# Attention with three banks for row maxima and one for outputs; GLA output tiles stored from ScalarE

### What does this kernel compute?

```python
def one_block(qi):
    s = jnp.einsum('bqhgd,bkhd->bhgqk', qi.astype(F32), k.astype(F32))
    p = jax.nn.softmax(s, axis=-1)
    return jnp.einsum('bhgqk,bkhd->bqhgd', p, v.astype(F32))
...
# gla_chunked, per chunk of 64 rows
a = jnp.where(mask, jnp.einsum('bnihd,bnjhd->bnhij', q_t, k_t), 0.0)
o_intra = jnp.einsum('bnhij,bnjhv->bnihv', a, v)
...
o_inter = jnp.einsum('bnihd,bnhdv->bnihv', q_t, s_prev)
return (o_intra + o_inter).reshape(B, T, H, DV), s_fin
...
# mixer
o_gla = rms_norm(o_f + o_b[:, ::-1], gla_g).astype(h.dtype)
o_gla = (o_gla * jax.nn.silu(og...))
out = jnp.concatenate([o_gla, o_att], axis=-1) @ w_out
```

### Which lines change?

FOLDED goes from two steps in nine to one, so GpSimd makes one pre-addition a unit and VectorE one addition more. The row maxima's banks go from two to three and the output banks from two to one; the chunk products, formerly in the idle output bank, now take a bank of the ring of three, and their sum is made at the head of VectorE's next step. In a unit's last step TensorE makes both value products early, in the first step of the next unit after everything else, where they wait for the earlier unit's outputs to be summed. In the GLA outputs ScalarE stores its tile itself, and SyncE loads the keys first, waiting for the scores that used the buffer and not for the outputs.

```diff
--- before.py
+++ after.py
@@ -673,7 +673,7 @@
     PLAN = [3, 2, 1, 2, 2, 3, 3, 0, 0]
     PLAN_FIRST = [3, 2, 1, 2, 2, 3, 3, 2, 0]
     AHEAD = 2
-    FOLDED = (2, 6)
+    FOLDED = (4,)
     BANKS = 3
     ADDS = 2 * NS - len(FOLDED)
 
@@ -711,9 +711,9 @@
         mod = ph.sb("mod", [P, 2, QUART])
         ada_w = g.ada_w.rearrange("l (k p) n -> p (l k) n", p=P)
         p_s = [ph.ps(f"p_s{i}") for i in range(BANKS)]
-        p_r = [ph.ps("p_r0"), ph.ps("p_r1")]
+        p_r = [ph.ps(f"p_r{i}") for i in range(3)]
         p_sum = ph.ps("p_sum")
-        p_o = [ph.ps("p_o0"), ph.ps("p_o1")]
+        p_o = ph.ps("p_o")
 
         ORDER = list(range(28)) + [32, 28, 33, 29, 34, 30, 35, 31]
 
@@ -749,25 +749,25 @@
 
 
             def __init__(self):
-                self.chunk, self.slots, self.ahead = None, [None] * SLOTS_P, iter([])
-                self.index, self.fin, self.ready, self.out, self.store, self.summed, self.done, self.ring = 1, None, None, None, None, None, [None, None, None], [None, None]
+                self.chunk, self.part, self.slots, self.ahead = None, None, [None] * SLOTS_P, iter([])
+                self.index, self.fin, self.ready, self.out, self.store, self.summed, self.done, self.ring = 1, None, None, None, None, None, [None, None, None], [None] * len(p_r)
             def item(self, sem, count):
 
-                bank, before = self.index % 2, self.ring[0]
+                bank, before = self.index % len(p_r), self.ring[0]
                 self.index += 1
-                self.ring = [self.ring[1], (sem, count)]
+                self.ring = self.ring[1:] + [(sem, count)]
                 return p_r[bank], before
 
             def pieces(self, n):
                 return [(v, i, self.item(s.mx, v.p0 + (i + 1))) for v, i in islice(self.ahead, n)]
 
-            def step(self, e, j, v, n, turn, load=None):
+            def step(self, e, j, v, n, turn, load=None, chunk=None):
 
 
 
                 S = Names()
                 S.now = (e, j) if e is not None else None
-                S.load, S.chunk, S.after = load, None, None
+                S.load, S.chunk, S.after = load, chunk, None
                 S.sum, S.val, S.fin, S.summed, S.reuse = self.done[2], self.done[0], None, self.summed, self.slots[0]
                 if self.chunk is not None and S.val is not None and S.val[0].n == self.chunk[0] + 1 and S.val[1] == 0:
                     S.after, self.chunk = self.chunk[1], None
@@ -777,6 +777,10 @@
                 if self.fin is not None:
                     S.fin = (self.fin, self.item(s.rec, self.fin.n + 1))
                 S.max = self.pieces(n) if e is not None else []
+                S.part = None
+                if chunk is not None and j == CHUNK_STEP:
+                    S.part = (chunk, self.item(s.mod, chunk[0] * 2 + (chunk[1] + 1)))
+                S.sent, self.part = self.part, S.part
                 S.store = self.store
                 self.store, self.out, self.ready = self.out, self.ready, self.fin
                 self.fin = S.val[0] if S.val is not None and S.val[1] == S.val[0].nds - 1 else None
@@ -790,8 +794,7 @@
                 for j in range(e.nds):
                     last = j == e.nds - 1
                     n = AHEAD if last else (PLAN if e.n else PLAN_FIRST)[j]
-                    S = self.step(e, j, v, n, v is not None and last, load if j == 0 else None)
-                    S.chunk = chunk
+                    S = self.step(e, j, v, n, v is not None and last, load if j == 0 else None, chunk)
                     yield S
                 if chunk is not None:
                     self.chunk = (e.n, chunk)
@@ -923,14 +926,12 @@
                         if i == 0:
                             pe.wait_ge(s.lo, b.g0 + (j + 1))
                             if j == 0:
-                                wait(pe, s.osum, b.n - 1)
-                                if S.after is not None:
-                                    pe.wait_ge(s.mod, S.after[0] * 2 + (S.after[1] + 1))
+                                wait(pe, s.osum, b.n)
                         sl = b.step_no[j] % SLOTS_P
                         v = g.vals[:, (b.kt0 + 2 * j + i) * KVH + b.kv, :]
                         cols = slice(i * ROW, (i + 1) * ROW)
-                        pe.matmul(p_o[b.par][:, :], v, thi[:, sl, cols], start=j == 0 and i == 0, stop=False)
-                        last = pe.matmul(p_o[b.par][:, :], v, tlo[:, sl, cols], start=False, stop=j == b.nds - 1 and i == 1)
+                        pe.matmul(p_o[:, :], v, thi[:, sl, cols], start=j == 0 and i == 0, stop=False)
+                        last = pe.matmul(p_o[:, :], v, tlo[:, sl, cols], start=False, stop=j == b.nds - 1 and i == 1)
                         if i == 1:
                             last.then_inc(s.pv, 1)
 
@@ -952,28 +953,39 @@
                         for h in range(G4):
                             last = pe.matmul(bank[:, h:h + 1], sums[:, b.par, h * P:(h + 1) * P], ones[:, 0:1], start=True, stop=True)
                         last.then_inc(s.ls, 1)
-                    if S.val:
+                    begins = S.val and S.val[1] == 0
+                    ends = S.val and not begins and S.val[1] == S.val[0].nds - 1
+                    if S.val and not begins:
                         values(0)
+                    if ends:
+                        values(1)
                     if pieces:
                         piece(*pieces.pop(0))
                     if S.now:
                         scores(1)
-                    if len(pieces) > 1:
-                        piece(*pieces.pop(0))
-                    if S.val:
+                    if begins:
+                        for p in pieces:
+                            piece(*p)
+                        values(0)
                         values(1)
-                    for p in pieces:
-                        piece(*p)
-                    if S.chunk is not None and S.now[1] == CHUNK_STEP:
-
-                        (e, j), (c, half) = S.now, S.chunk
-                        wait(pe, s.osum, e.n)
+                    else:
+                        if len(pieces) > 1:
+                            piece(*pieces.pop(0))
+                        if S.val and not ends:
+                            values(1)
+                        for p in pieces:
+                            piece(*p)
+                    if S.part is not None:
+
+                        (c, half), (bank, before) = S.part
+                        if before:
+                            pe.wait_ge(*before)
                         pe.wait_ge(s.aw, c * 16 + 16)
                         pe.wait_ge(s.cpad, 1)
                         for k in range(KC):
                             for q in range(4):
                                 col = half * HALF + q * QUART
-                                last = pe.matmul(p_o[1 - e.par][q * COLS:(q + 1) * COLS, 0:QUART], cpad[:, k, :], aw[:, k, col:col + QUART],
+                                last = pe.matmul(bank[q * COLS:(q + 1) * COLS, 0:QUART], cpad[:, k, :], aw[:, k, col:col + QUART],
                                                  start=k == 0, stop=k == KC - 1)
                         last.then_inc(s.chunk, 1)
 
@@ -1001,7 +1013,7 @@
                         b = S.fin[0]
                         act.wait_ge(s.pv, b.g0 + b.nds)
                         wait(act, s.osum, b.n)
-                        act.activation(osb[:, :], p_o[b.par][HD:P, :], ACT.Copy).then_inc(s.osb, 1)
+                        act.activation(osb[:, :], p_o[HD:P, :], ACT.Copy).then_inc(s.osb, 1)
                     if S.store:
                         b = S.store
                         act.wait_ge(s.oo, b.n + 1)
@@ -1078,6 +1090,11 @@
                         dve.tensor_tensor(p_sum[:, :], p_sum[:, :], half, ALU.add).then_inc(s.sum, 1)
 
                 def step(S):
+                    if S.sent is not None:
+                        (c, half), (bank, _) = S.sent
+                        dve.wait_ge(s.chunk, c * 2 + (half + 1))
+                        dve.wait_ge(s.adab, c * 32 + 32)
+                        dve.tensor_tensor(mod[:, half, :], bank[:, 0:QUART], adab[:, half, :], ALU.add).then_inc(s.mod, 1)
                     for p in S.early:
                         piece(*p)
                     if S.turn_sums:
@@ -1090,7 +1107,7 @@
                         b, (bank, _) = S.fin
                         dve.wait_ge(s.osb, b.n + 1)
                         wait(dve, s.oo, b.n - 1)
-                        ov = p_o[b.par][0:HD, :].rearrange("p (n e q) -> p n e q", e=2, q=P)
+                        ov = p_o[0:HD, :].rearrange("p (n e q) -> p n e q", e=2, q=P)
                         sv = osb[:, :].rearrange("p (n e q) -> p n e q", e=2, q=P)
                         for e in range(2):
                             last = dve.tensor_tensor(osum[e * HD:(e + 1) * HD, b.par], ov[:, :, e, :], sv[:, :, e, :], ALU.add)
@@ -1109,11 +1126,6 @@
```

(17 more changed lines are left out.)

### What does the profiler show before the change?

One profiled execution on the slowest core, in us unless ns is written; L12 is line 12 of the kernel. 1 busy time (PEld: TensorE's weight loads), 2 busy tenths in 40 slices (PEclk: granted clock), 3 DMA queues, 4 the chain that ended last, 5 costly groups with the idle time before them and its releaser, 6 DMA issues. The chain is left out here.

```text
span 3332.5 us, 48435 instructions
## 1 busy us (share of the span) xinstructions
PE 3163.3 (95%) x18066; PEld 2767.8 (83%) x18066; DVE 2377.7 (71%) x3263; ACT 1712.5 (51%) x2475; POOL 1718.4 (52%) x918
## 2 busy tenths in 40 slices
PE   6999999999997999998899799999999999999998
PEld 5986777777775997878688699999999999788886
DVE  4888999999996774349533688889888887223367
ACT  5867888888887784211344444443443333211122
POOL 2658999999997111101023377767766774000001
PEclk8999999999998999999999899999999999999999
DMA  6432101111111344338566577757785775554576
GB/s 223 163 122 79 49 22 50 45 51 45 47 33 58 135 150 134 113 117 259 168 214 196 168 243 231 239 161 227 228 257 155 222 220 158 213 188 178 180 262 220
DMA packets 434297, 518.42 MB, mean 156 GB/s; under 512 B 39712, under 2 KB 325328, under 8 KB 434064
## 3 DMA queue, kind: packets, MB, share of 16 engines
q1 hardware_dynamic: 387600, 414.46, 39.1%
q10 hardware_dynamic: 43440, 91.07, 7.9%
q0 software_dynamic: 3024, 9.80, 0.7%
HBM read 341.62 MB, written 173.64 MB: 155 GB/s over the span
## 5 line engine op out<-in xcount | busy, mean ns | idle before, releaser
L867 POOL TENSOR_TENSOR att_tlo<-att_prob,att_thi 128x1024 fp32r<-128x1024 f32 x292 | 694.3, 2403 | 41.7 <-ACT att_thi L1024 40.9
L168 PE MATMUL fu_p<-fu_hhi,fu_whi 128*128 128x384 f32 x1848 | 620.2, 336 | 24.9 <-PEq L113 17.3
L170 PE MATMUL fu_p<-fu_hhi,fu_wlo 128*128 128x384 f32 x1848 | 619.1, 335 | 0.0
L169 PE MATMUL fu_p<-fu_hlo,fu_whi 128*128 128x384 f32 x1848 | 619.1, 335 | 0.0
L1019 ACT ACTIVATE att_prob<-att_p_s 128x512 f32<-128x512 f32 x584 | 340.2, 591 | 88.4 <-PE att_p_s L919 81.2
L168 PEld LDWEIGHTS fu_p<-fu_hhi,fu_whi 128*128 128x128 f32 x1848 | 348.2, 188 | 27.3 <-issue 17.7
L1051 DVE TENSOR_REDUCE att_mx<-att_p_r 128x1 f32<-128x512 f32 x496 | 331.0, 684 | 33.4 <-PE att_p_r L882 32.3
L169 PEld LDWEIGHTS fu_p<-fu_hlo,fu_whi 128*128 128x128 f32 x1848 | 348.4, 189 | 0.0
L170 PEld LDWEIGHTS fu_p<-fu_hhi,fu_wlo 128*128 128x128 f32 x1848 | 348.2, 188 | 0.0
L1024 ACT ACTIVATE att_thi<-att_prob 128x1024 fp32r<-128x1024 f32 x292 | 309.7, 1061 | 9.3
L1866 POOL TENSOR_TENSOR fu_wsum<-fu_ws 128x1024 f32<-128x1024 f32 x66 | 182.7, 2768 | 237.0 <-DMA fu_ws<-in_w_ffn_dram 174.7
(11 more groups left out here) (371 smaller groups left out, 8027.4 us busy)
## 6 DMA issues: line engine op xcount, KB each, us to landing
fu_ws<-in_w_ffn_dram SPq DMA_DIRECT2D x132, 512.0 KB, 8.4
gated_d<-fu_out SPq DMA_DIRECT2D x99, 448.0 KB, 5.9
fd_src<-gated_d SPq DMA_DIRECT2D x63, 704.0 KB, 4.1
second_d<-fu_hs ACTq DMA_DIRECT2D x77, 512.0 KB, 3.3
fu_hs<-in_w_ffn_dram ACTq DMA_DIRECT2D x121, 256.0 KB, 4.3
fd_second<-second_d SPq DMA_DIRECT2D x40, 512.0 KB, 5.8
fd_w<-second_d SPq DMA_DIRECT2D x37, 512.0 KB, 5.3
ga_h<-hT_d SPq DMA_DIRECT2D x36, 512.0 KB, 4.2
```

The costliest lines, as they stand in the source:

```text
L168: pe.matmul(out, ah, bh, start=first, stop=False)
L169: pe.matmul(out, ah, bl, start=False, stop=False)
L170: return pe.matmul(out, al, bh, start=False, stop=last)
L867: pool.tensor_tensor(tlo[:, sl, :], prob[:, sl, :], thi[:, sl, :].bitcast(F32), ALU.subtract).then_inc(s.lo, 1)
```

### How fast was the old version?

| | |
|---|---|
| time, median of 3 | 3334.68 us (3331.65 to 3334.72) |
| the profiled execution | 3334.31 us, span 3332.5 us |
| busy over the span: TensorE, VectorE, ScalarE, GpSimd | 95%, 71%, 51%, 52% |
| one GpSimd subtraction (L867), 128x1024 | 2403 ns, x292, 694.3 us in all |
| one piece reduced by VectorE (L1051), 128x512 | 684 ns, x496, 331.0 us in all |
| one row-sum addition by VectorE (L1078), 128x512 | 693 ns, x420, 290.9 us in all |

### What was expected?

The prediction took GpSimd to bound attention, with VectorE the next limit; 17 us less there and 3 us less in the GLA outputs made 20, so 3334.7 - 20 = 3314.7, predicted as 3315 us, range 3296 to 3337.

### Did it help?

New time over old: 1.0022, so close to no change.

The changed kernel took 3343.3 us (median of 9 runs, the fastest 3340.0) against 3334.7 us before: ratio 1.0022, 95% interval 1.0012 to 1.0031. It is slower by about 0.2%; 3315 us had been forecast. One of the nine runs fell in a slow state of the chip (3591.8 us, mean granted clock 0.832 against 0.974 to 0.977 in the others) and is left out of the ratio; the median of the other eight is 3342.8 us.

The account below looks back on a forecast made before the run.

Parts of the forecast that it names:

- GpSimd bounds the kernel, and relieving it is worth up to 41 us: Attention, about 300 to 1,067 us: GpSimd, busy 97.77 of 100 us, loses 39.5 us of pre-adds; at most 41 could go.
- VectorE takes over the additions at 21 us and keeps 24 of its 62 idle us: Attention: VectorE gets some 30 more adds, 21 us, becomes the next limit and keeps about 24 idle us; stage at 750.
- The third row-maximum bank removes part of the waits: Attention: a third p_r bank removes part of VectorE's waits; no separate size given.
- The single output bank's wait stays about as long, because the products are moved apart: Attention, unit ends: VectorE's 25.6 us wait for the output copy stays about as long, partly covered by products moved apart.
- The rival in the prediction: Attention: TensorE waits about 1 us per unit at one output bank, 35 us, giving about 3350; slower had chance 0.14.
- the 20 us of gains: Whole kernel: the forecast saving, 17 us in attention and 3 us in the GLA outputs.
- attention's 17: Attention, about 300 to 1,067 us: the stage falls from 767 to 750 us, 17 us less.
- GLA outputs: 3 us less: GLA outputs: keys start earlier and the store leaves SyncE's queue, but query copies still wait and transfers are dense: 3 us less.

### Why was the prediction wrong?

The main cause of the measured outcome is the single output bank. TensorE stood 1.08 to 1.18 us in nearly every unit until the earlier unit's outputs had been copied by ScalarE and summed by VectorE: 31.9 us between 300 and 1040 us of the changed kernel, nothing in that stretch before. That ate up nearly all that the rest of the change gave back. With one thing changed, ScalarE's copy moved ahead of its rounding, the wait fell to 11.1 us and the changed kernel took 3317.6 us in place of 3343.3 (ratios to the kernel before 0.9943 and 1.0022), about 26 us less. Not shown is how much of this the early copy would give with two output banks, as it wasn't tried in the kernel before.

- *GpSimd bounds the kernel, and relieving it is worth up to 41 us.* This step failed. It read the bound off the busy share, 97.77 of 100 us. The kernel before with one pre-addition instead of two, in step 2, took the same time (ratio 0.9996, 0.9987 to 1.0006), with GpSimd's idle time before its subtractions up from 19.7 to 61.6 us between 300 and 1040 us. The Trainium skill, page "Perfetto Trace Analysis", section "Identifying the Most-Contended Engine", advises to take occupancy as the measure for GpSimd and to optimize the most occupied engine first; in this case the measurement differs and decides. The waits point to TensorE and VectorE handing two row-maximum banks to and fro: the weight loads of the row maxima stood idle 75.7 us, a row that the prediction quoted but did not take for the bound. A run with a third such bank alone, which would show it, was not made.
- *VectorE takes over the additions at 21 us and keeps 24 of its 62 idle us.* The count was right (462 row-sum additions of both kinds between 300 and 1100 us went to 492, and their time from 319.6 to 340.3 us), but it says little: in the kernel before, the one pre-addition left the time as it was when it stood in step 2, and with it in step 4, as the change has it, that kernel got slower (3352.6 us, 1.0047). The reading that fits, argued and not shown by itself, is that the addition that comes back in step 2 lengthens a chain of VectorE work between the summing of the outputs and the row maxima that TensorE waits for, and the one in step 6 falls into a gap. In the changed kernel a unit without a chunk product takes 23.85 us with one pre-addition and 23.86 with two, so VectorE's additions did not set its length there.
- *The third row-maximum bank removes part of the waits.* Right as far as the waits show: the weight loads of the row maxima were idle 75.7 us before and 19.6 after. The changed kernel with ScalarE's copy early and two pre-additions takes 23.16 us for a unit without a chunk product, against 23.99 in the kernel before; the bank's share of that was not run by itself.
- *The single output bank's wait stays about as long, because the products are moved apart.* This step failed too, and it is the term that decided. It was counted as VectorE's old wait for the copy (25.6 us, 33.6 after), and not as a new stop of TensorE. The moved products cover about 3 us between the unit's last product and the next one's first, but the copy starts 2.45 us after the data is ready and takes 0.59, and the sums take 0.85. The rival in the prediction named this mechanism with 35 us and a time of 3350; the mechanism and the size of the wait were right (34.4 us between 300 and 1100 us), while its time still set the 20 us of gains against it, of which attention's 17 rested on GpSimd.
- *Not in the sum: the chunk product now queues for a bank of the ring.* It waits 8.7 us for VectorE, and the units with a chunk product grew from 24.77 to 25.27 us, 6.2 us in thirteen of them. With the chunk product two steps later in the unit it waits 4.6 us, and they take 25.0.
- *Not in the sum: the clock.* Three units without a chunk product take 25.4 us in the changed kernel's trace where the others take 23.85, in stretches where the granted clock falls to 0.50: 4.2 us more than before. With ScalarE's copy early no such fall is seen between 280 and 1030 us. Why the clock falls in some of these waits and not in others is open.
- *GLA outputs: 3 us less.* The direction was right: 5.1 us in the traces (125.6 to 120.5), and 120.0 to 120.3 in four more kernels with this part. The score products' waits for transfers, 14.4 and 11.9 us before, are down to 0.8 and 0.6, and VectorE is then busy 19.4 of 20 us (1540 to 1560 us). It wasn't run by itself.

So +12.8 in attention and -5.1 in the GLA outputs stand where -17 and -3 were forecast. The 12.8 are 6.2 in the units with a chunk product, 4.2 in the three units of low clock and 3.6 in the last units, less 1.2 in the rest: there the wait at the output bank just about cancelled the gain. Two output banks beside three for the row maxima were not tried.

### What carries over to other kernels?

A busy share near 100% doesn't show that an engine sets the pace; halve one of its costs alone, look at the period of the loop, and ask which engine's in-order queue waits for whom. When a buffer goes from two to one, count the whole round trip on every engine that must pass it, above all what stands ahead of the freeing operation in that engine's queue: here moving a 0.59 us copy ahead of 1.06 us of other work gave back 26 us. And an operation that is handed to another engine can cost nothing in one place of its queue and time in another (ratios 0.9996 and 1.0047 here), so the step to which it returns is part of the change.

### What did the runs show of the hardware that was not expected?

GpSimd's recorded spans overlap, so they can't be added up. With ScalarE's copy early and two pre-additions, its nine subtractions of 2.41 us and two pre-additions of 1.30 make 24.3 us, but the units repeated every 24.76 and 23.16 us, 23.96 on average. From start to start, back to back, the same operations took about 2.36 and 1.25 us:

```profile
508.06 1.30 POOL L868 TENSOR_TENSOR att_fold<-att_prob 128x512 f32<-128x512 f32 x1
509.31 9.53 POOL L870 TENSOR_TENSOR att_tlo<-att_prob,att_thi 128x1024 fp32r<-128x1024 f32 x4
518.79 1.30 POOL L868 TENSOR_TENSOR att_fold<-att_prob 128x512 f32<-128x512 f32 x1
```

That makes 23.7 us a unit: GpSimd was nearly full there, but not over.

TensorE's clock fell to its lower level within, or up to 0.6 us behind, waits of about 1.1 us that recurred once a unit: four times between 300 and 1040 us of one execution, none there in the kernel before. In the four variants of the changed kernel it fell six more times between 280 and 1040 us, each time in such a wait (1.09 to 1.34 us) or up to 0.7 us behind it; in the two variants of the kernel before, which have two output banks, it did not fall in that stretch. Products of 512 columns then started every 0.43 us instead of 0.23. The Trainium skill, page "TensorE: Matmul & The Clock Gate", Part 1, names the two levels, 1.2 and 2.4 GHz; the granted clock of 0.50 and 1.00 here agrees.
